# Moving SBUF buffers by 64 bytes: the stream's high and low halves off a multiple of 128, the merged halves and a pair of weight buffers on one

## The diff under test

It declares three buffers of 16 fp32 (64 bytes in each partition) that nothing reads or writes. The first stands before xth and moves xth and xtl by 64 bytes; the second stands behind them, so that everything from hth on has moved by 128 bytes; the third stands before mh and moves mh, ml, ahead_hi and ahead_lo by another 64.

```diff
+STEP64 = 16
...
         xres = sb("xres", [P, NT, D], F32)
+        sb("x_pad", [P, STEP64], F32)
         xth = sb("xth", [P, KD, S], F32R)
         xtl = sb("xtl", [P, KD, S], F32R)
+        sb("h_pad", [P, STEP64], F32)
         hth = [sb(f"hth{i}", [P, 2, S], F32R) for i in range(2)]
         htl = [sb(f"htl{i}", [P, 2, S], F32R) for i in range(2)]
...
         p2.close()
+        sb("m_pad", [P, STEP64], F32, ph)
         mh = sb("mh", [P, KD, S], F32R, ph)
         ml = sb("ml", [P, KD, S], F32R, ph)
```

## What the kernel has to compute

```python
def swiglu(h, w_gu, w_down):
    u = h @ w_gu
    g, v = u[..., :D_FF], u[..., D_FF:]
    return (jax.nn.silu(g) * v) @ w_down
...
    proj = jnp.einsum("bsd,dn->bsn", u, w_in[l])
...
    merged = (g_a * jnp.einsum("bsk,kd->bsd", o_a, w_branch_a[l])
              + g_b * jnp.einsum("bsk,kd->bsd", o_b, w_branch_b[l]))
    mix = jnp.einsum("bsd,de->bse", merged, w_out[l])
    x = layer_norm(DEEPNORM_ALPHA * x + mix, ln1_g[l], ln1_b[l])
    h = jnp.square(jax.nn.relu(jnp.einsum("bsd,df->bsf", x, w_ff1[l])))
    ff = jnp.einsum("bsf,fd->bsd", h, w_ff2[l])
    x = layer_norm(DEEPNORM_ALPHA * x + ff, ln2_g[l], ln2_b[l])
```

## Baseline

| | before |
|---|---|
| median of 3 runs | 1135.06 us (1131.28 to 1135.55) |
| profiled execution | 1131.98 us, span 1130.2 us |
| PE busy | 1086.7 us (96%), 6326 matmuls |
| DVE busy | 708.4 us (63%) |
| ACT busy | 574.3 us (51%) |
| granted TensorE clock | 0.991 |
| share of the chain that ended last, PE | 84% |

### Its profile

The page is one execution under the profiler, slowest core; times in us unless marked ns, Lnnn a source line. Parts: engine busy times, 40 slices in busy tenths (PEclk is TensorE's granted clock), DMA queues, the critical chain, the costliest instruction groups (busy, mean ns, idle before and its releaser), DMA issues.

```text
span 1130.2 us, 15598 instructions
## 1 busy us (share of the span) xinstructions
PE 1086.7 (96%) x6326; PEld 948.3 (84%) x6326; DVE 708.4 (63%) x935; ACT 574.3 (51%) x819; POOL 32.3 (3%) x46
## 2 busy tenths in 40 slices
PE   6999899999999899998999999999999998999997
PEld 5998688888888899776888888898799878899996
DVE  6877764544558765775565455475667586555556
ACT  5899563443456454654544354454455343444441
POOL 1100010000000000000100000000000100000000
PEclk9999999999999899999999999999999999999999
DMA  6654556556544665001484654654343454655541
GB/s 208 203 160 156 161 182 224 178 161 220 186 149 150 170 222 192 1 1 39 140 285 162 221 184 160 216 175 160 117 145 113 166 193 142 210 192 182 193 139 37
DMA packets 128502, 183.50 MB, mean 162 GB/s; under 512 B 7680, under 2 KB 104128, under 8 KB 128304
## 3 DMA queue, kind: packets, MB, share of 16 engines
q1 hardware_dynamic: 126912, 178.08, 48.5%
q0 software_dynamic: 1232, 4.08, 1.3%
q10 hardware_dynamic: 288, 0.36, 0.1%
HBM read 181.45 MB, written 1.05 MB: 161 GB/s over the span
## 4 chain that ended last, share of the span: by engine, by line
PE 84%; DVE 6%; ACT 6%; issue 2%; DMA 0%; POOL 0%; DVEq 0%; ACTq 0%
PE bank L597 80%; PE bank L600 4%; ACT whi L1347 2%; ACT L1334 2%; DVE wlo L1877 1%; DVE xres L1883 1%; ACT work L1334 1%; DVE xc L1883 1%; DVE bn L2664 0%; ACT ii L1334 0%; ACT rr L1334 0%; DMA xres<-in_x 0%; DVE xtl L1877 0%; DVE ob L1877 0%; ACT xc L1334 0%
## 5 line engine op out<-in xcount | busy, mean ns | idle before, releaser
L1877 DVE TENSOR_TENSOR wlo<-raw,whi 128x2048 fp32r<-128x2048 f32 (+2 forms) x173 | 389.6, 2257 | 169.7 <-ACT whi L1347 168.1
L1347 ACT CAST whi<-raw 128x2048 fp32r<-128x2048 f32 (+4 forms) x172 | 323.2, 1885 | 93.2 <-PE bank L597 93.2
L597 PE MATMUL bank<-whi,xth 128*128 128x512 f32 (+2 forms) x528 | 206.8, 395 | 5.6 <-DVE xtl L1877 5.6
L597 PE MATMUL bank<-wlo,xth 128*128 128x512 f32 (+2 forms) x528 | 202.0, 386 | 0.0
L597 PE MATMUL bank<-xth,whi 128*128 128x256 f32 x640 | 183.0, 288 | 4.9 <-DVE wlo L1877 2.8
L597 PE MATMUL bank<-xtl,whi 128*128 128x256 f32 x640 | 180.9, 285 | 0.0
L597 PE MATMUL bank<-xth,wlo 128*128 128x256 f32 x640 | 179.2, 284 | 0.0
L597 PE MATMUL bank<-whi,xtl 128*128 128x512 f32 (+2 forms) x528 | 143.6, 386 | 0.0
L597 PEld LDWEIGHTS bank<-xth,whi 128*128 128x128 f32 x640 | 122.9, 193 | 8.1 <-DVE wlo L1877 3.4
L597 PEld LDWEIGHTS bank<-xtl,whi 128*128 128x128 f32 x640 | 122.9, 193 | 0.6
L597 PEld LDWEIGHTS bank<-whi,xth 128*128 128x128 f32 x528 | 99.5, 189 | 27.8 <-issue 8.7
(11 more groups left out here) (273 smaller groups left out, 1542.8 us busy)
## 6 DMA issues: line engine op xcount, KB each, us to landing
raw<-in_ffn_w_gu SPq DMA_DIRECT2D x88, 512.0 KB, 5.0
raw<-in_w_ff SPq DMA_DIRECT2D x32, 1024.0 KB, 5.4
raw<-in_ffn_w_down SPq DMA_DIRECT2D x22, 1024.0 KB, 4.9
raw<-in_w_in SPq DMA_DIRECT2D x20, 1024.0 KB, 5.1
raw<-in_a_w_in SPq DMA_DIRECT2D x12, 1024.0 KB, 6.7
raw<-in_b_w_q SPq DMA_DIRECT2D x8, 792.0 KB, 5.8
raw<-in_a_w_out SPq DMA_DIRECT2D x6, 1024.0 KB, 4.9
raw<-in_kv_w SPq DMA_DIRECT2D x6, 1024.0 KB, 5.2
```

The source lines that it names most:

```text
L597: return pe.matmul(out_, lhs, rhs, start=start, stop=stop, skip_group_check=True)
L1347: act.copy(hi_of(u)[0:np_, 0:n], raw[u % N_RAW][0:np_, 0:n]).then_inc(sig["rounded"], 1)
L1877: return dve.tensor_tensor(out_, x, y, op)
```

## Expected

TensorE was taken to bound the kernel, with 80.1% of the span on the matmul line. Terms of -3.2, -1.0, +3.1 and +0.3 us summed to about -0.8 us, giving 1133.5 us, range 1127.5 to 1138.5.

## Timing with the edit

Change in run time: +0.71%.

| | before | after |
|---|---|---|
| median of 11 runs each | 1131.81 us (1129.88 to 1137.16) | 1140.65 us (1137.26 to 1145.84) |
| ratio after/before | | 1.0071, 95% interval 1.0053 to 1.0089 |
| profiled execution | 1131.98 us, span 1130.2 us | 1137.26 us, span 1135.4 us |

The kernel became slower by 0.71%, about 8.0 us (0.0071 x 1131.81); the two medians by themselves lie 8.8 us apart. The two profiled executions lie 5.3 us apart.

What follows compares the result with a forecast made beforehand.

Steps and rivals of the forecast that it cites:

- the price of holding xth and xtl on 64: 3 x 496 matmuls holding xth or xtl as stationary operand: lose 2.1 ns each, as mh shows, +3.1 us.
- hth was left out of the sum: Matmuls holding hth or htl: by declared sizes they stay on offset 0 modulo 128, so no term was given.
- mh was forecast to gain 2.1 ns and 1.0 us: 480 matmuls with mh or ml, moving from offset 64 to 0 modulo 128: gain 2.1 ns each, -1.0 us.
- The streamed xth was forecast at -2.4 ns and -3.2 us: 1,344 matmuls streaming xth or xtl outside the mixer, moving from 0 to 64: -2.4 ns each, -3.2 us.
- The row with the ahead weights: Window read as xth on 0 over ahead weights on 64, 112.6 ns; the ahead unit's 48 give back 0.3 us.
- The alternative that the forecast gave for a slower kernel: Stationary xth loses 3.1 us, streamed one gains nothing, less 1.0: near 1137 us; chance of slower 0.08.
- the main sum: Matmul pitch terms for streamed xth, mh, held xth and the ahead unit, together about -0.8 us.
- The alternative for a faster kernel: Offset of the pair counts: streamed 1,344 gain 7.4 ns each, 9.9 us, near 1127 us; faster by over 0.5%: 0.18.

## Review

### Why the prediction was wrong

The forecast was 1133.5 us, no change that matters, as the sum of small gains and a small loss, -0.8 us. Measured: 0.71% slower, 1140.65 us, +8.0 us. The 1133.5 us stood on a time of before of 1135.06 us, the median of 3 runs; that of 11 is 1131.81 us. So by luck of that base the forecast time looks nearer to the measured one than the forecast change does.

The pitch is the time from the start of one matmul to the start of the next. An operand is held when it is loaded into the array, and streamed when it moves through it. The ahead buffers are one more pair of weight buffers, declared behind mh and ml.

The main cause of the slowdown is that a matmul which holds activations in the array and streams 512 columns of weights has a pitch that depends on the distance between the two operands modulo 256 bytes. The change moved the three kinds of held buffers that matter most, xth, hth and mh (each with its low half), and each to a dearer distance. Mean pitches in ns, each range that of a buffer's groups of matmuls in one trace:

| held operand, distance to the weights modulo 256 | pitch |
|---|---|
| 0 | 227.0 (hth before), 227.7 to 228.3 (xth before) |
| 192 | 228.3 to 229.9 (mh before), 229.0 to 229.5 (xth moved there); 227.9 to 231.0 (mh, in the kernels that moved it by 256) |
| 64 | 232.6 to 234.0 (xth after), 233.2 to 233.8 (mh moved there) |
| 128 | 231.4 to 233.2 (hth after), 232.9 to 233.4 (mh after), 232.2 to 233.5 (xth moved there) |

- The step that failed was the price of holding xth and xtl on 64 (1,488 matmuls). It was taken as 2.1 ns from the matmuls that held mh, which was said to lie on 64 too. That is so modulo 128 only; modulo 256 mh lay on 192, the cheap side. The term was +3.1 us. The mean rise of the three groups of matmuls that hold them was 5.3 ns, so 1,488 x 5.3 = 7.9 us. With xth alone moved to 64 the kernel was 0.45% (5.1 us) slower, which is this loss less what the streamed xth gave back.
- hth was left out of the sum because it stayed on a multiple of 128. The pads moved it by 128, and the pitch of its 528 matmuls rose by 5.3 ns, +2.8 us. Moving everything from hth on by 128 and nothing else, so that no offset changed modulo 128, made the kernel 0.43% (4.9 us) slower.
- mh was forecast to gain 2.1 ns and 1.0 us by landing on 0. It landed on 128 modulo 256 and lost 4.2 ns, 480 x 4.2 = +2.0 us. Moved by its own 64 bytes alone it does land on 0, and then takes 227.5 to 228.1 ns instead of 228.3 to 229.9: a gain of 1.3 ns, in the forecast's direction.
- The streamed xth was forecast at -2.4 ns and -3.2 us, for the 1,344 matmuls outside the mixer. Their mean pitch went from 121.0 to 118.7 ns, -3.1 us. The size was right by luck: it came from a window in which ch, an activation buffer of the mixer, was streamed at 117.6 ns, but ch lay at another distance, and its median gap was 113 to 114 ns.
- The row with the ahead weights was read with its operands exchanged. In that stage (`gate_tile`) xth is held and the ahead weights are streamed, 256 columns of them, so the row doesn't price xth streamed. The mean pitch of its 48 matmuls went from 114.3 to 118.0 ns, a loss of 0.2 us, near the 0.3 us forecast.
- The new sum is +7.9 + 2.8 + 2.0 - 3.1 = +9.6 us, against 8.0 us measured (6.0 to 10.1 by the interval). It takes each of these matmuls as adding its whole rise to the time, which wasn't shown. It leaves out ch and cl, which went from 192 to 64: their 144 held matmuls rose by 4.6 ns, 0.7 us.

That the matmuls see the distance and not the place was shown by moving all buffers together by 64 bytes: ratio 1.0007 (0.9986 to 1.0028), every block of a SwiGLU at 16.36 to 16.38 us as before. That the rule is not one of 128 bytes was shown with the opposite sign: with xth on 192 instead of 64, the same offset modulo 128 and every other buffer in the same place, the kernel took 1127.74 us instead of 1137.79, and was faster than before (1132.4 us; ratio 0.9943, 0.9923 to 0.9963).

In the traces most of the loss sits in the SwiGLUs. A block of 72 matmuls, of which 48 hold xth or xtl and 24 hth or htl, went from 16.36 to 16.77 us; over the 22 blocks of both that would be about 9 us, an estimate. In the last feed-forward gain and loss cancel (157.49 and 157.60 us). The two profiled executions differ by only 5.3 us, and the clock accounts for about what is missing to 8.0. A piece of 96 matmuls between the two SwiGLUs took 17.40 us before, at a granted clock of 0.81, and 14.47 us after, at 1.00. Nothing ties these 2.9 us to where the buffers lie: among executions of one kernel, before or after, the granted clock of the whole ranged from 0.986 to 0.995, and in the profiled execution of every experiment's kernel it fell at that place as well. The piece took 16.0 to 17.3 us there wherever it was whole, 16.08 where nothing had moved against anything else, and the median gaps of the matmuls in it are the same before and after to within 1 ns.

The alternative that the forecast gave for a slower kernel, near 1137 us, had the right sign, but not for its own reason: it had the held xth lose and the streamed one gain nothing, and the streamed one did gain. Its size was short because the held xth was priced as in the main sum. The alternative for a faster kernel, near 1127 us, had the offset of the pair count, with 7.4 ns for the streamed xth. The pair does count, but that price belongs to 192: with xth there the streamed matmuls gained 5.2 ns (121.0 to 115.8) and the kernel took 1127.74 us; on 64 they gained 2.3.

The Trainium skill, "TensorE: Matmul & The Clock Gate", section "Step-by-step: what each phase is for", says that loading the next tile's weights doesn't take SBUF read bandwidth from the running matmul. Read as "so it doesn't matter where the two operands lie", that doesn't hold here, and the measurement decides: at a granted clock of 1.00 and with the same instructions, the pitch of the 512-column matmuls that hold hth, with a load before each, went from 226.7 to 232.1 ns. Whether bandwidth is what they lose, no run here shows, nor what in the memory or the engine makes the difference.

### What to carry to other kernels

Before a layout change is costed, write down each operand's offset at a finer modulus than the one that the change speaks of, and follow every pad through all buffers declared after it: here two pads of 64 bytes left everything behind them 128 off. Take a price from a row only if its pair of operands has the same distance; here the same held buffer at two distances that agree modulo 128 (0 and 128, or 64 and 192) had mean pitches 4 to 6 ns apart. Where thousands of matmuls hold one operand and stream another, try a few distances on the chip: here the medians spanned 1127.7 to 1140.7 us without any other edit. And compare the granted clock of two traces stretch by stretch before their spans are compared: here it hid 2.9 us of the 8.

### What the runs showed of the hardware

- A 512-column fp32r matmul with a weight load before each has a mean pitch of 227 to 228 ns at distance 0, about 229 at 192 (single groups 228 to 231), and 231 to 234 at 64 and 128 (held minus streamed, modulo 256). It follows the distance: the one common shift tried, of 64 bytes, changed no large group's pitch by more than 0.7 ns. Matmuls of 396 columns show nothing of it: at 192 and at 64 their median gap was 180 to 181 ns.
- A 256-column matmul is cheapest elsewhere. With xth streamed over held weights the median gap was 120 ns at distance 0, 118 at 64, 118 to 120 at 128 and 114 at 192 (streamed minus held). The ahead weights streamed over held xth agree: 113 ns at 192 (before), 118 at 64 (after, and with xth on 128), 120 at 128 (with xth alone on 64), 120 at 0 (with mh alone moved, and with xth on 192). So the cheapest place for a buffer used in both roles is a compromise: with xth on 192 the held role cost 1.3 ns more and the streamed role, outside the mixer, 5.2 ns less.
- The distance modulo 256 isn't the whole rule. ch streamed at a distance of 192 had a median gap of 113 to 114 ns before and with xth on 128, but 117 to 118 ns with xth on 64 or 192, although ch lay at the same address in these last three. Why stays open.
- The weight loads show nothing of it in the 512-column form: those of hth and htl take 188 ns before and 188 to 189 after. In the 256-column form they do:

```profile
L597 PEld LDWEIGHTS bank<-xtl,whi 128*128 128x128 f32 x640 | 122.9, 193 | 0.6
```

This is before; after, at distance 64, the same group is at 189 ns:

```profile
L605 PEld LDWEIGHTS bank<-xtl,whi 128*128 128x128 f32 x640 | 120.3, 189 | 0.6
```
